# Weight pieces in transfers of up to 4 MB, with the low parts written over the raw ones

## The edit

There are 12 raw slots in place of 8. The low part is written over the raw piece that it was made from, and the three `w_lo` slots are gone; the small `taps` buffer moves onto a part of `side` to make room. A raw slot is now loaded again once TensorE has used the piece (`piece_used`). Pieces 60 to 135 and 140 to 155 come four at a time (4 MB, rows of 32 KB); 20 to 59, 136 to 139 and 156 to 163 come in pairs; 0 to 19 and 164 to 181 alone. The host lays out the weights to match.

```diff
-RAW, HI, LO = 8, 4, 3
-GROUP, PAIR_GROUP = 4, 4
-PAIRED, UNPAIRED = 74, (PIECES - 5) // 2 * 2
+RAW, HI = 12, 4
+GROUP = 4
+PAIRS, QUADS = ((20, 60), (136, 140), (156, 164)), ((60, 136), (140, 156))
+
+def run_of(p):
+    return 4 if any(a <= p < b for a, b in QUADS) else 2 if any(a <= p < b for a, b in PAIRS) else 1
+
+def run_start(p):
+    return p - p % run_of(p)
...
+    def interleaved_run(p, n):
+        src, o = weights(p)
+        return src[o:o + n * P * PIECE].rearrange("(j g c) -> g j c", j=GROUP, c=n * PIECE)
...
     raw = sb("raw", [P, RAW, PIECE])
-    w_lo = sb("w_lo", [P, LO, PIECE], "lo", dt=F32R)
+    w_lo = [sb(f"w_lo{i}", [P, PIECE], "raw", i * PIECE, F32R) for i in range(RAW)]
+    at["taps"] = at["side"] + 4 * S_X
...
 # sync: load(p)
-                if paired(p):
-                    if p % 2 == 0:
-                        sp.wait_ge(lo_done, p + 1 - RAW + 1)
-                        sp.dma_start(raw[:, p % RAW:p % RAW + 2, :]..., interleaved_pair(p))
+                n = run_of(p)
+                if p != run_start(p):
                     return
-                if p >= RAW:
-                    sp.wait_ge(lo_done, p - RAW + 1)
+                if p + n > RAW:
+                    sp.wait_ge(piece_used, p + n - RAW)
+                if n > 1:
+                    sp.dma_start(raw[:, p % RAW:p % RAW + n, :]..., interleaved_run(p, n))
...
             for p in range(WHOLE + 1, PIECES):
-                sp.wait_ge(lo_done, p - RAW + 1)
+                sp.wait_ge(piece_used, p - RAW + 1)
...
 # vector: split(first, last)
                     dve.wait_ge(hi_done, p + 1)
-                    if p >= LO:
-                        dve.wait_ge(piece_used, p - LO + 1)
-                    dve.tensor_tensor(w_lo[:, p % LO, :], raw[:, p % RAW, :], w_hi[:, p % HI, :].bitcast(F32),
+                    dve.tensor_tensor(w_lo[p % RAW][:, :], raw[:, p % RAW, :], w_hi[:, p % HI, :].bitcast(F32),
```

More of the change, by code:

```diff
@@ L148, in weights @@
             if p >= first:
-                return src[(p - first) // 2]
+                return src.rearrange("r x -> (r x)"), (p - first) * P * PIECE
     def interleaved(p):
[L153 to L160, removed]
+        src, o = weights(p - p % 2)
+        return src[o:o + 2 * P * PIECE].rearrange("(h j g c) -> h g j c", h=2, j=GROUP, c=PIECE)[p % 2]
+    def interleaved_run(p, n):
+        src, o = weights(p)
+        return src[o:o + n * P * PIECE].rearrange("(j g c) -> g j c", j=GROUP, c=n * PIECE)
     def landings(p):
-        return 16 * sum(1 for q in range(p % RAW, p + 1, RAW) if not (paired(q) and q % 2))
+        return 16 * sum(1 for q in range(p % RAW, p + 1, RAW) if q == run_start(q))
     at = {}
@@ L172, in region @@
         top[0] += (4 * words + 31) // 32 * 32
-    for name, words in (("raw", RAW * PIECE), ("hi", HI * PIECE), ("lo", LO * PIECE),
+    for name, words in (("raw", RAW * PIECE), ("hi", HI * PIECE),
                         ("early", max(KD * (SM + 3 * NX), NF * SR + 4 * C + 16)),
@@ L177, in build @@
                         ("gain", D), ("half", 2 * C),
-                        ("ws", 2 * NSGU * NR), ("mixf", NSGU * NR), ("taps", 18 * NR), ("pooled", NPOOL * NR),
+                        ("ws", 2 * NSGU * NR), ("mixf", NSGU * NR), ("pooled", NPOOL * NR),
                         ("corr", CH * NF), ("corr_part", NF),
@@ L183, in build @@
     assert top[0] <= nc.sbuf_usable_end, (top[0], nc.sbuf_usable_end)
+    at["taps"] = at["side"] + 4 * S_X
+    assert 18 * NR <= KD * NM
     def sb(name, shape, where=None, plus=0, dt=F32):
@@ L328, in load @@
             def load(p):
-                if paired(p):
-                    if p % 2 == 0:
-                        sp.wait_ge(lo_done, p + 1 - RAW + 1)
-                        sp.dma_start(raw[:, p % RAW:p % RAW + 2, :].rearrange("p s c -> p (s c)"),
-                                     interleaved_pair(p)).then_inc(landed[p % RAW], 16)
-                    return
-                if p >= RAW:
-                    sp.wait_ge(lo_done, p - RAW + 1)
-                sp.dma_start(raw[:, p % RAW, :],
-                             interleaved(p)).then_inc(landed[p % RAW], 16)
+                n = run_of(p)
+                if p != run_start(p):
+                    return
+                if p + n > RAW:
+                    sp.wait_ge(piece_used, p + n - RAW)
+                if n > 1:
+                    sp.dma_start(raw[:, p % RAW:p % RAW + n, :].rearrange("p s c -> p (s c)"),
+                                 interleaved_run(p, n)).then_inc(landed[p % RAW], 16)
+                else:
+                    sp.dma_start(raw[:, p % RAW, :], interleaved(p)).then_inc(landed[p % RAW], 16)
             sp.dma_start(side[:, 0:S_FIRST], side_d[:, 0:S_FIRST]).then_inc(side_in, 16)
@@ L381, in halves @@
                 hi = w_hi[:, p % HI, kt * cols:kt * cols + width]
-                lo = w_lo[:, p % LO, kt * cols:kt * cols + width]
+                lo = w_lo[p % RAW][:, kt * cols:kt * cols + width]
                 pe.matmul(bank, lhs, hi, start=first, stop=False)
@@ L416, in in_piece @@
                         lo0 = kt * cols + at_col
-                        hi, lo = w_hi[:, p % HI, lo0:lo0 + w], w_lo[:, p % LO, lo0:lo0 + w]
+                        hi, lo = w_hi[:, p % HI, lo0:lo0 + w], w_lo[p % RAW][:, lo0:lo0 + w]
                         pe.matmul(bank, ax_hi[:, k, :], hi, start=first, stop=False)
@@ L639, in split @@
                 for p in range(first, last + 1):
-                    first_of = p - p % 2 if paired(p) else p
-                    act.wait_ge(landed[first_of % RAW], landings(first_of))
+                    act.wait_ge(landed[run_start(p) % RAW], landings(run_start(p)))
                     if p >= HI:
@@ L898, in split_parts @@
                     dve.wait_ge(hi_done, FINE + part + 1)
-                    dve.tensor_tensor(w_lo[:, p % LO, o], raw[:, p % RAW, o], w_hi[:, p % HI, o].bitcast(F32),
+                    dve.tensor_tensor(w_lo[p % RAW][:, o], raw[:, p % RAW, o], w_hi[:, p % HI, o].bitcast(F32),
                                       ALU.subtract).then_inc(lo_done, 1)
@@ L1359, in apart @@
     def apart(w, first):
-        out = np.empty((len(w) // 2, 2 * P * PIECE), np.float32)
-        for i in range(len(out)):
-            if PAIRED <= first + 2 * i < UNPAIRED:
-                rows = w[2 * i:2 * i + 2].transpose(1, 0, 2).reshape(P // PAIR_GROUP, PAIR_GROUP, 2 * PIECE)
-                out[i] = rows.transpose(1, 0, 2).reshape(-1)
-            else:
-                rows = w[2 * i:2 * i + 2].reshape(2, P // GROUP, GROUP, PIECE)
-                out[i] = rows.transpose(0, 2, 1, 3).reshape(-1)
-        return out
+        out, i = [], 0
+        while i < len(w):
+            n = run_of(first + i)
+            if n > 1:
+                rows = w[i:i + n].transpose(1, 0, 2).reshape(P // GROUP, GROUP, n * PIECE)
+                out.append(rows.transpose(1, 0, 2).reshape(-1))
+            else:
+                n = 2
+                rows = w[i:i + 2].reshape(2, P // GROUP, GROUP, PIECE)
+                out.append(rows.transpose(0, 2, 1, 3).reshape(-1))
+            i += n
+        return np.concatenate(out).reshape(len(w) // 2, -1)
     shared = {"w_in": apart(win_p, 0), "w_out": apart(wout_p, P_OUT), "w_up": apart(wup_p, P_UP),
```

## The computation

```python
def block(x, pool_prev, conv_prev, ffn_prev, start, ...):
    h = rmsnorm(x, g_mix_pre)
    p = h @ w_in                                    # 2048 -> 4352
    ya, new_pool = pool_mixer(p[..., :o1], ...)
    yb, new_conv = short_conv_mixer(...)
    yc, v_rows = sgu_mixer(...)
    mix = jnp.concatenate([ya, yb, yc], axis=-1) @ w_out   # 2048 -> 2048
    x = x + rmsnorm(mix, g_mix_post)
    f, new_ffn = conv_ffn(rmsnorm(x, g_ffn_pre), ffn_prev, ffn_up, ...)
    x = x + rmsnorm(f, g_ffn_post)

def conv_ffn(x, prev, up, cw, cb, down):
    a = x @ up                                      # 2048 -> 2 * 5632
    gate, val = jnp.split(a, 2, axis=-1)
    gc, new = causal_conv(gate, prev, cw)
    h = jax.nn.gelu(gc + cb, approximate=True) * val
    return h @ down, new                            # 5632 -> 2048
```

## Baseline

| what | before |
|---|---|
| median of 3 runs | 588.97 us (588.78 to 589.38) |
| profiled execution | 590.09 us, span of its slowest core (3) 588.3 us |
| spans of the 8 cores | 583.1 to 588.3 us |
| busy share of PE, DVE, ACT | 80%, 82%, 68% |
| weights' DMA queue | 193.24 MB, 96.4% of 16 engines' span |
| HBM | 329 GB/s over the span |

### Profiler output for the unedited kernel

The page is one execution under the profiler, slowest core; times in us unless marked ns, Lnnn a source line. Parts: engine busy times, 40 slices in busy tenths (PEclk is TensorE's granted clock), DMA queues, the critical chain, the costliest instruction groups (busy, mean ns, idle before and its releaser), DMA issues.

```text
span 587.9 us, 6615 instructions; the slowest of 8 cores (583.1 to 588.3 us)
## 1 busy us (share of the span) xinstructions
PE 470.8 (80%) x2012; PEld 341.7 (58%) x2012; DVE 484.4 (82%) x462; ACT 398.3 (68%) x317; POOL 10.8 (2%) x28
## 2 busy tenths in 40 slices
PE   3799989898974977858778687876878789788794
PEld 3577857675643655646556465654655555455584
DVE  3665698989988999887888889788897877777796
ACT  4664685868786778576675676766767668576673
POOL 2020000100000000000000000000000000000000
PEclk9879987989996989999897998899898887877886
DMA  8999999999999999999999999999999999999981
GB/s 260 326 346 338 347 336 333 342 340 341 342 342 334 342 338 339 348 348 342 334 345 342 348 334 344 336 332 346 346 339 342 343 349 333 348 346 346 341 278 36
DMA packets 20805, 193.85 MB, mean 330 GB/s; under 512 B 2552, under 2 KB 2825, under 8 KB 4388
## 3 DMA queue, kind: packets, MB, share of 16 engines
q1 hardware_dynamic: 20468, 193.24, 96.4%
q0 software_dynamic: 304, 0.21, 0.1%
HBM read 192.86 MB, written 0.58 MB: 329 GB/s over the span
## 4 chain that ended last, share of the span: by engine, by line
DMA 42%; PE 21%; DVE 17%; issue 9%; ACT 9%; SPq 1%; DVEq 0%; ACTq 0%
DMA raw<-w_up 24%; DMA raw<-w_down 15%; DVE w_lo L890 14%; ACT w_hi L645 8%; PE acc L383 7%; PE acc L384 6%; DMA raw<-w_in 3%; PE acc L420 1%; PE acc L419 1%; PE acc L418 1%; PE tp L383 1%; PE tp L384 1%; PE tp L522 1%; DVE gate_y L1143 1%; PE tp L484 0%
## 5 line engine op out<-in xcount | busy, mean ns | idle before, releaser
L890 DVE TENSOR_TENSOR w_lo<-raw,w_hi 128x2048 fp32r<-128x2048 f32 x178 | 401.2, 2289 | 80.6 <-ACT w_hi L645 54.8
L645 ACT ACTIVATE w_hi<-raw 128x2048 fp32r<-128x2048 f32 x178 | 333.2, 1906 | 124.7 <-DMA raw<-w_up 56.8
L383 PE MATMUL acc<-w_hi,mix 128*112 128x512 f32 x416 | 179.2, 431 | 60.7 <-DVE w_lo L890 57.5
L384 PE MATMUL acc<-w_lo,mix 128*112 128x512 f32 x416 | 172.9, 416 | 0.0
L383 PEld LDWEIGHTS acc<-w_hi,mix 128*112 128x112 f32 x416 | 78.0, 188 | 107.4 <-issue 85.3
L384 PEld LDWEIGHTS acc<-w_lo,mix 128*112 128x112 f32 x416 | 78.3, 188 | 21.7
L383 PE MATMUL acc<-w_hi,h_st 128*112 128x512 f32 (+1 forms) x176 | 73.4, 426 | 20.2 <-DVE w_lo L890 19.8
L384 PE MATMUL acc<-w_lo,h_st 128*112 128x512 f32 (+1 forms) x176 | 70.8, 411 | 0.0
L383 PE MATMUL acc<-w_hi,a 128*122 128x512 f32 (+1 forms) x144 | 61.9, 434 | 9.0 <-DVE w_lo L890 9.0
L384 PE MATMUL acc<-w_lo,a 128*122 128x512 f32 (+1 forms) x144 | 60.1, 421 | 0.0
L383 PEld LDWEIGHTS acc<-w_hi,h_st 128*112 128x112 f32 x176 | 36.1, 205 | 40.0 <-issue 32.6
(11 more groups left out here) (146 smaller groups left out, 289.3 us busy)
## 6 DMA issues: line engine op xcount, KB each, us to landing
raw<-w_up SPq DMA_DIRECT2D x32, 2048.0 KB, 17.9
raw<-w_down SPq DMA_DIRECT2D x19, 2048.0 KB, 17.5
raw<-w_in SPq DMA_DIRECT2D x34, 1024.0 KB, 12.5
raw<-w_up SPq DMA_DIRECT2D x24, 1024.0 KB, 15.7
raw<-w_out SPq DMA_DIRECT2D x16, 1024.0 KB, 11.8
raw<-w_down SPq DMA_DIRECT2D x3, 1024.0 KB, 17.1
raw<-w_down SPq DMA_DIRECT2D x4, 512.0 KB, 16.7
raw<-w_down SPq DMA_DIRECT2D x4, 256.0 KB, 15.5
```

Source lines behind the costliest of these rows:

```text
L383: pe.matmul(bank, lhs, hi, start=first, stop=False)
L384: return pe.matmul(bank, lhs, lo, start=False, stop=last)
L645: act.activation(w_hi[:, p % HI, :], raw[:, p % RAW, :], ACT.Copy).then_inc(hi_done, 1)
L890: dve.tensor_tensor(w_lo[:, p % LO, :], raw[:, p % RAW, :], w_hi[:, p % HI, :].bitcast(F32), ALU.subtract).then_inc(lo_done, 1)
```

## A guess before measuring

The prediction took weight transfer by the DMA engines as the bound, with row size the only thing moving there. Its terms were summed to a gain of 1 to 4 us, taken as 2.2: 586.8 us, between 584.2 and 591.5.

## Measured

New time over old: 1.0038, so close to no change.

| what | before | after |
|---|---|---|
| median of 18 runs each | 588.89 us (588.29 to 591.08) | 590.98 us (588.83 to 594.72) |
| ratio | | 1.0038, 95% interval 1.0022 to 1.0054 |
| profiled execution | 590.09 us, span 588.3 us | 594.72 us, span 593.0 us |
| spans of the 8 cores | 583.1 to 588.3 us | 583.3 to 593.0 us |

The kernel became slower by 0.38%, about 2.1 us, where 586.8 us and a gain were forecast; the time is inside the stated range. The chip has a slower state in some executions: all times and ratios here are of runs outside it, and only two of the seven runs with rows by two, at the end of the experiments, had to be left out. The profiled execution after is the slowest of its 18, so its stretches show the loss larger than the median has it. The runs also scatter more: 5.9 us from lowest to highest, against 2.8 before.

What follows compares the result with a forecast made beforehand.

Steps and rivals of the forecast that it cites:

- the way to the slower side that the range allowed for: Each column chunk where TensorE's clock falls: DMA idles about 0.5 us in 11 chunks, 594 us; slower by over 0.2%: 0.17.
- The path is the transfer of weights: Both long stretches, core 3: DMA engines busy at 1.00; VectorE at 84% and ScalarE at 67% do not set the pace.
- step 5: After four pieces land: 16 to 18 us of work against two queued 12.3 us transfers, some 5 us before the queue empties.
- Rows of 16 KB in place of 8 KB: Pieces 20 to 59 gain 0.4 to 1.8 us, 60 to 73 gain 0.1 to 0.6, 164 to 175 lose 0.1 to 0.5.
- The four more slots: At the start, where the rate was lowest, four more slots allow earlier loads, for up to 0.5 us.
- Rows of 32 KB gain another half of the first step: 78 pieces going from 16 to 32 KB rows, some 240 us: estimated gain 0.4 to 1.8 us.
- the first step: Rows going from 8 to 16 KB, which gave 0.3% to 1.5% in rate; pieces 20 to 59 should gain 0.4 to 1.8 us.
- The tail stays: Behind the last landing, with matmuls at a granted clock of 0.77, the tail stays as it is.

## Looking back

### Why the prediction was wrong

The forecast was 586.8 us, a gain of 2.2 us; measured was a loss of 2.1 us, to 590.98 us (ratio 1.0038). The main cause is the transfers of four, through two separate costs: the order in which their 32 KB rows lie in DRAM, and one wait for free slots at the start of `w_up`. With pairs in place of all transfers of four, the changed kernel took 588.27 us, 0.9976 of the kernel before. With either cost alone put back it took 590.40 us (rows of 32 KB in the interleaved order by four, where row 4g+j lies at place 32j+g, from piece 72 on) or 589.91 us (slots gated four at a time, rows of 16 KB). The two add up to 2.13 + 1.64 = 3.8 us, and the change stands 1.0038 - 0.9976 = 0.62%, or 3.7 us, above the kernel with pairs. The sum that the prediction made becomes: 12 slots and release by the matmul 0, wider pairs -1.2, order of the 32 KB rows +2.1, wait at the start of `w_up` +1.6, together +2.5 us against a measured +2.1. That 590.98 us lies inside the forecast's range of 584.2 to 591.5 us owes nothing to its steps: the way to the slower side that the range allowed for was another. The forecast also put the sum of its terms at 1 to 4 us of gain, where they add up to 0.4 to 4.6.

1. *The path is the transfer of weights, and the compute engines do not set the pace.* Right for the steady part. From 230 to 390 us the eight cores had a mean of 343.5 GB/s before and 337.5 after in the profiled executions, at a DMA share of 1.00 in both, while the subtraction took 2289 and 2287 ns. One reading was off: VectorE was 84% busy only from 240 to 540 us; from 110 to 220 us, the other long stretch, it was 92% busy before (101.49 of 110 us on core 3). At the start of `w_up` the pace was set by VectorE's norm and TensorE's first matmuls instead (step 5).
2. *Rows of 16 KB in place of 8 KB gain 0.4 to 1.8 us for pieces 20 to 59, a little more for 60 to 73, and lose a little for 164 to 175.* Right in sum. With only the 12 slots, the low part in place and the release by the matmul the kernel took 589.43 us, with pairs from 20 to 163 it took 588.27: 1.2 us. The three parts were not measured one by one.
3. *The four more slots gain up to 0.5 us at the start.* Not seen: the kernel with the 12 slots and the old grouping was at 0.9998 (0.9984 to 1.0011) of the kernel before, which cannot rule out 0.5 us.
4. *Rows of 32 KB gain another half of the first step, 0.4 to 1.8 us.* This step failed. It took the gain of one doubling for a law of row length. At best, in plain order, rows of 32 KB gained nothing over pairs (588.34 against 588.27 us, each 0.9976 of the kernel before). Against pairs, rows of 32 KB in the order by four cost 2.1 us where they were used from piece 72 on, with 336 to 341 GB/s in place of 342 to 345. Length is not what did it: the same transfers took 590.40 us by four, 596.62 by two (row 2g+j at place 64j+g), 743.64 by eight (row 8g+j at place 16j+g) and 588.34 in plain order (row p at place p). The layout groups rows by four, whatever their length, and with rows twice as long every distance in DRAM doubles; the prediction looked at the length and not at the distances. Why one order is good and another bad the runs leave open. The distance between neighbouring rows is not enough: it is 16 x 32 = 512 KB in the order by eight, at 211 to 226 GB/s, and 32 x 16 = 512 KB in the pairs, at 342 to 345. The runs show only that the order decides, over a range from 211 to 343 GB/s.
5. *When four pieces have landed they are used up in 16 to 18 us, so 5 us of queued transfers remain.* The margin was misreckoned (two transfers of 12.3 us less 16 to 18 us leave 6.6 to 8.6), but that some is left was right where it was worked out, in the steady part: with gating in fours from piece 72 on the kernel took 588.23 us, no more than with ordinary pairs (588.27). It failed at the start of `w_up`, which the prediction did not look at. There TensorE must wait for the norm, a slot now comes free only with TensorE, and the transfer of pieces 60 to 63 waited 24.0 us, to 194.74 us. From 185 to 230 us the mean rate of the cores fell from 340 to 322 GB/s. The way to the slower side that the prediction did name, an empty queue in each of the 11 column chunks, did not occur: from 230 to 390 us, over several chunks, the DMA share stayed at 0.99 to 1.00 on every core after the change.
6. *The tail stays.* Its clock did not: on core 3 it was 0.77 before and 1.00 after, from 540 to 588 us (before, cores 2 and 3 had 0.77 and the other six 0.91 to 0.94; after, the eight had 0.92 to 1.00). Core 3 was behind and still moving 268 GB/s there, against 233 before, and the higher clock did not save it: its span was 592.4 us in the profiled execution after, against 588.3 before. What the clock was worth no run took apart.

The Trainium skill, in "DMA: Bandwidth & Descriptors", section "Latency and other measured facts", lists copies of tiles of 16 KB per partition that run at 207 GB/s with a row pitch of 512 KB and slower at larger powers of two, and calls lock-stepped streams that fall on the same HBM channels an inference. Here, with loads into SBUF, the order by eight has its neighbouring rows 512 KB apart and ran at 211 to 226 GB/s, close to that figure. But the pairs have theirs 512 KB apart too and ran at 342 to 345, and rows 1 MB (by four) and 2 MB (by two) apart ran at 336 to 341 and 332 to 341, so a distance alone does not foretell the rate here. The mechanism is not shown by any run.

The Trainium skill, in "DMA: Bandwidth & Descriptors", section "The descriptor swizzle", says that in a transfer to 128 partitions a DMA engine serves two sets of four partitions (0 to 3 and 32 to 35 for the first, 4 to 7 and 36 to 39 for the second). The order by eight was built on eight neighbouring rows per engine. By that split, the first two engines would start 64 rows of 32 KB, that is 2 MB, apart in it, and not the 32 KB that were wanted; in the order by four they would start 32 KB apart, and in plain order 128 KB. These distances are estimates from the Trainium skill's split; no trace here names the engine of a row. As plain order was the fastest, engines that start close together would not be what helps.

### What to carry to other kernels

When a buffer's release moves to a later engine, look for the one place where that engine is held up by something else (here a norm between two weight matrices), and count the slots there, not in the steady part; a larger transfer makes that count coarser. When a transfer gets longer rows, its layout in DRAM must be chosen anew and measured: read GB/s beside the DMA share, since it was 1.01 at 211 GB/s and 1.00 at 345. And before extending a gain by another doubling, run that doubling alone.

### What the runs showed of the hardware

- The order of 32 KB rows in DRAM moved the time of the same bytes by 26%: 743.64 us by eight, 596.62 by two, 590.40 by four, 588.34 in plain order.
- A core whose neighbour idles moves more. These are the busy tenths and rates of core 0 after, from 180 to 230 us, in slices of 1.25 us:

```profile
DMA  9999999999859999999979959995999499999899
GB/s 354 354 328 354 315 354 332 317 354 367 301 184 393 446 419 419 419 393 393 262 216 419 367 157 315 367 341 157 393 400 341 157 367 419 341 328 315 315 393 367
```

  After its own short gap (the 8 and the 5) it reached 393 to 446 GB/s for about 9 us; from 195 to 204 us it moved 404 GB/s in the mean while core 1 had a DMA share of 0.87 and 289 GB/s. The kernel with slots gated four at a time and rows of 16 KB shows it more clearly, from 195 to 200 us: cores 1, 4 and 7, busy at 0.97 to 1.00, moved 374, 377 and 413 GB/s while cores 0, 5 and 6, their neighbours, were busy at 0.64 to 0.69 and moved 223 to 259. The limit in the long stretches, where every core had 338 to 346 GB/s before the change, is thus shared between two cores. The Trainium skill, "HBM Reference", section "Specifications (TRN2)", says that two cores share a domain's bandwidth and that one alone reaches about 425 GB/s; these rates agree with the sharing, and no core streamed alone here.
- After a gap the rate stays low for a while though the DMA engines count as busy again. From 205 to 230 us, behind the gap at the start of `w_up`, the eight cores had a mean of 320 GB/s at a share of 0.98 to 1.02 after the change, and 332 in the kernel with the same gating and rows of 16 KB; with pairs and no gap it was 345 in the same stretch. From 230 us on the kernel with rows of 16 KB was back at 343 to 346. No run took this apart. (Single slices of 1.25 us, as above, swing between 157 and 446 GB/s; a row of 32 KB seems to be counted whole in one slice, since slices of 0.25 us of the same core show 0 beside 1442, so much of that swing can be the counting.)
